# Four zero matmuls behind the first row of a shared projection, and z transposes and spread products moved to other rows, in an eight-core Hyena and attention layer

## The chip, the cores and the metric

The kernel runs on eight cores of one Trainium2 chip, one program on all of them. The metric is the device time in microseconds of the slowest core. The engines are named as the profile names them: PE is TensorE (its weight loads are PEld), ACT is ScalarE, DVE is VectorE, POOL is GpSimd, and SP issues the DMAs.

## The reference, cut to what matters

One layer of an encoder trunk is applied to a prompt of 1024 tokens and a sample of 256 tokens, so 1280 columns in all, with 1024 features each.

```python
xn = _rmsnorm(x, attn_norm_w)
proj = xn @ w_in
hy, q_lat, kv_lat, k_rope = ...          # columns of proj
# inside _hyena, with hy = 3 x 512 columns:
x0, x1, v = jnp.split(_short_conv(hy, conv_w, conv_b), HY_STREAMS, axis=-1)
h = jnp.sin(freq * (z @ filt_w1 + filt_b1))
h = jnp.sin(freq * (h @ filt_w2 + filt_b2))
h = h @ filt_w3
zz = v * x1                              # convolved with the filters h, plus a bias
```

Latent attention, an output projection, an MLP and a gated embedding follow; the change leaves all of them alone.

## The kernel before, in words

Every core computes the x1 and v columns of the projection for all 1280 tokens ("shared"), since the long convolution needs them all; the rest is split over the cores by tokens.

The shared projection has eight column blocks of 128, numbered i = 0 to 7: even i is a block of x1, odd i the block of v that goes with it. Its contraction over 1024 features is cut into eight rows k = 0 to 7 of 128. To keep float32 accuracy on a reduced-precision product, each operand is split into a high and a low half: ACT makes the high one (`XH` from `xraw`, `wh` from the weight tile `ring`), DVE the low one (`XL`, `wl`). `products(i, k, ...)` issues nine matmuls: three pairs of halves times three chunks of columns (512, 512, 256). "A row" below is these nine.

The order on PE is written out by hand. `warm_up` multiplies zeros of a tile `warm` (320 columns, a result that nobody reads) while the first inputs come. `shared_first` runs blocks 0 and 1 together, row by row, because the rows of x arrive by DMA one after the other. `shared(i, aside)` runs one block for all eight k. A dictionary `aside` names small work that is issued after the row k:

- `filter_layer` multiplies the implicit filter's layers (`feat` and `hst` by `fw`); layer 0 waits for the DMA of `fw`.
- `spread_rx` spreads the reciprocal norms (a diagonal tile `xdiag`) over the partitions, part 0 for 1024 tokens, part 1 for the last 256; ACT's `rx_copy` takes them to `RX`.
- `turn_z(c, g)` transposes the product z (`zc`) of channel block c, in three groups g; ACT's `z_out` takes them to `ZT`.
- `own_sums` adds up the squares `sqo` of the core's own columns; `own_turn` turns the reciprocal root `rxo` that comes of it.

Four engines follow their own programs in order. On ACT the stretch in question reads: `filter_turns(1, ...)`, `filter_sine(1)`, `rx_copy(0)`, the squares `sqo`, `split(3)` (the high half `wh` of block 3), `rx_copy(1)`, and then for each block i the split of block i + 3, `middle(i)` (the short convolution's middle tap, into `x1c` or `zc`), and in blocks 2, 4 and 6 the `z_out`s. On DVE it reads: `argument(1)`, the mask of `hst`, `low(3)` (the low half `wl` of block 3), a wait for both copies of `RX`, and then for each block `normed(i)` (`uraw` = products times `RX`), `low(i + 3)`, `sides(i)` (the outer taps, and for odd i the product z). After `sides(3)` it takes the sums of `own_sums` from PSUM, and ACT's root and a DVE reciprocal make `rxo`. POOL halves `sqo` in three additions behind ACT's squares. SP loads the weight tiles `wz`: from block 4 on, the load of block i waits until `low(i - 2)` has read its buffer, and ahead of block 7's SP also waits for `own_sums` and loads `wkvr`.

A block's products wait for its `wh` and its `wl`; `turn_z(0, 0)` waits for the first z; `turn_z(0, 2)` for the `z_out` of the first group; `own_turn` waits for `rxo`.

Of the kernel before, what the change touches and what calls it, by code (L numbers as in the profile page):

```python
# [98 lines left out]
def build(nc, A, OUT):  # L99
    with ExitStack() as ctx:  # L100
# [158 lines left out]
        def bank(k, n=BANK):  # L259
            return ps[:, k * BANK:k * BANK + n]  # L260
# [4 lines left out]
        def cols(t, k, n):  # L265

            return t[:, k * n:(k + 1) * n]
# [111 lines left out]
        def filter_bank(layer, n):  # L379

            return bank(3 + n if layer else 6 + n % 2)
# [146 lines left out]
        def _(pe):  # L528
            mm = nc.tensor.matmul

            def filter_layer(layer, n):

                w, h, rows = (fw1, feat, 64) if layer == 0 else (fw2, fhid, P)
                if layer == 0:
                    pe.wait_ge(filt_in, 48)
                    if n == 2:
                        pe.wait_ge(filt_lin, 1)
                else:
                    pe.wait_ge(filt_sin, 1)
                    pe.wait_ge(raw_ev, 2)  # L540
                mm(filter_bank(layer, n)[0:rows, :], w[:, :], h[0:w.shape[0], n * BANK:(n + 1) * BANK],
                   start=True, stop=True).then_inc(filt_mm, 1)

            def spread_rx(part):

                if part == 0:
                    pe.wait_ge(xdiag_ready, TT)
                    pe.wait_ge(filt_lin, 3)
                    for n in range(2):
                        ins = mm(bank(6 + n), ones[:, :], cols(xdiag, n, BANK), start=True, stop=True)  # L550
                else:
                    pe.wait_ge(rx_cp, 1)
                    ins = mm(bank(6, LS), ones[:, :], xdiag[:, LP:T], start=True, stop=True)
                ins.then_inc(rx_mm, 1)
# [14 lines left out]
            def products(i, k, first, last):  # L569

                for w, x, ready in ((wh, XH, x_hi), (wh, XL, x_lo), (wl, XH, w_lo)):
                    if first and w is wh:
                        pe.wait_ge(ready, k + 1)
                    if k == 0:
                        pe.wait_ge(w_hi if w is wh else w_lo, i + 1)
                    for a, n in CHUNKS:
                        ins = mm(acc(i)[:, a:a + n], cols(w[i % 3], k, P), x[:, k * T + a:k * T + a + n],  # L577
                                 start=k == 0 and w is wh and x is XH, stop=k == KD - 1 and w is wl)
                if last:
                    ins.then_inc(pz_mm, 1)  # L580

            def warm_up():

                pe.wait_ge(const_ready, 2)
                for n in range(14):
                    mm(bank(7, 2 * KVR), warm[:, 0:P], warm[:, :], start=True, stop=True)

            def shared_first(aside):

                for k in range(KD):  # L590
                    for i in range(2):
                        products(i, k, True, k == KD - 1)
                    if k in aside:
                        aside[k]()

            def shared(i, aside):
                if i < 5:
                    pe.wait_ge(raw_ev, i - 1)
                    if i == 3:
                        pe.wait_ge(filt_lin, 6)  # L600
                else:
                    pe.wait_ge(pz_ev, i - 1)
                for k in range(KD):
                    products(i, k, False, k == KD - 1)
                    if k in aside:
                        aside[k]()

            def turn_z(c, g):

                pe.wait_ge(z_done, c + 1)  # L610
                if c == 0:

                    pe.wait_ge(rx_cp, 2)
                if c == 1:

                    pe.wait_ge(rxot_ready, 1)
                if 3 * c + g >= 2:

                    pe.wait_ge(zt_ev, 3 * c + g - 1)
                a, b = ((0, 4), (4, 8), (8, TT))[g]  # L620
                for t in range(a, b):
                    col = t * P + (t >= LP // P)
                    ins = nc.tensor.transpose(cols(bank(6 + (3 * c + g) % 2), t - a, P), zc[:, col:col + P], ident[:, :])
                ins.then_inc(zt_mm, 1)
# [363 lines left out]
            def second_layer():  # L988
                for j in range(KD):
                    if j % 3 == 0:  # L990
                        group_free(G_MLP2 + j // 3)
                    for q in range(4):
# [5 lines left out]
                            ins = split_part(r, G_MLP2 + j // 3, j % 3, hidden_pair, (k,), KD * q, 4 * KD - 1)  # L998
                        ins.then_inc(ring_used, 1)

            warm_up()
            shared_first({0: lambda: (filter_layer(0, 0), filter_layer(0, 1)), 1: lambda: filter_layer(0, 2)})
            shared(2, {0: lambda: (filter_layer(1, 0), filter_layer(1, 1)), 1: lambda: filter_layer(1, 2),
                       4: lambda: spread_rx(0), 6: lambda: spread_rx(1)})
            shared(3, {7: lambda: turn_z(0, 0)})
            shared(4, {0: lambda: turn_z(0, 1), 2: lambda: turn_z(0, 2), 4: own_sums, 7: own_turn})
            shared(5, {1: lambda: turn_z(1, 0), 3: lambda: turn_z(1, 1), 5: lambda: turn_z(1, 2)})
            shared(6, {})
            shared(7, {1: lambda: turn_z(2, 0), 3: lambda: turn_z(2, 1), 5: lambda: turn_z(2, 2)})
# [1154 lines left out]
```

## Time and profile before

| | us |
|---|---|
| median of 3 runs (lowest to highest) | 487.45 (487.38 to 487.67) |
| the profiled execution's own time | 487.56 |
| its span on the slowest core, core 4 | 485.8 |
| spans of the eight cores | 482.9 to 485.8 |

The span runs from the first to the last instruction of a core. A row of the timeline gives the start, the busy time, the engine, the source line and the operation of a group of like instructions, how many there were, and in brackets how long the engine stood idle before it and which work ended that. A zero matmul stands in the timeline as two instructions: the first fourteen are 28 there. The granted clock is 1.00 at 2.4 GHz and 0.50 at 1.2 GHz.

### The profile page before, as it was taken

The page shows a single profiled execution, that of the slowest core. Times are in us where ns is not written, and L with a number is a line of the kernel's source. Part 1 is how long each engine was busy: PE and PEld are TensorE (multiplying, and loading weights), DVE is VectorE, ACT ScalarE, POOL GpSimd, SP SyncE. Part 2 cuts the span into 40 slices and gives each one's busy share as a digit, 9 for nine tenths or more (in the row PEclk, how much of TensorE's full clock was granted, in tenths as well). Part 3 has the DMA queues.
Part 4 walks back from the last instruction along what each step waited for, and adds up shares of the span by engine and source line. Part 5 has one row for each costly group of instructions (what it writes and reads, how often), then busy time and mean ns, then how long its engine had stood idle before and what let it go on. Part 6 is the DMA issues. An engine that isn't in the chain of part 4 may idle for free. (4 is left out here: it accounts for less than half of the span.)

```text
span 485.8 us, 7449 instructions; the slowest of 8 cores (482.9 to 485.8 us)
## 1 busy us (share of the span) xinstructions
PE 474.3 (98%) x2950; PEld 407.1 (84%) x2950; DVE 334.3 (69%) x420; ACT 258.6 (53%) x444; POOL 112.6 (23%) x81
## 2 busy tenths in 40 slices
PE   8899999999999999999999999999999999999996
PEld 6588688788899975555556999999999999999996
DVE  2470479846426176999898567567999986676766
ACT  4496553422123648788982131346666665555554
POOL 0000130000000133689997210033222322000000
PEclk9899999999999999999999999999999999999999
DMA  8999711202015110000005800319977798788801
GB/s 201 315 292 286 228 61 45 98 1 86 1 54 164 51 43 0 2 0 1 1 1 148 298 2 4 127 46 291 312 249 214 276 289 266 253 256 261 251 32 55
DMA packets 19415, 67.55 MB, mean 139 GB/s; under 512 B 2610, under 2 KB 3731, under 8 KB 19124
## 3 DMA queue, kind: packets, MB, share of 16 engines
q1 hardware_dynamic: 19380, 67.06, 44.2%
q8 instruction: 24, 0.39, 0.3%
q14 instruction: 11, 0.09, 0.1%
HBM read 66.40 MB, written 0.66 MB: 138 GB/s over the span
## 5 line engine op out<-in xcount | busy, mean ns | idle before, releaser
L1535 DVE TENSOR_TENSOR wsl<-ring,wsh 128x1024 fp32r<-128x1024 f32 x69 | 90.6, 1337 | 21.7 <-ACT wsh L1288 21.5
L1288 ACT ACTIVATE wsh<-ring 128x1024 fp32r<-128x1024 f32 x69 | 72.8, 1058 | 36.0 <-PE ps L948 36.0
L947 PE MATMUL ps<-xwp,wsh 128*128 128x320 f32 x256 | 66.5, 347 | 0.0
L947 PE MATMUL ps<-hidp,wsh 128*128 128x320 f32 x256 | 66.1, 346 | 0.0
L948 PE MATMUL ps<-xwp,wsl 128*128 128x160 f32 x256 | 60.4, 236 | 0.0
L948 PE MATMUL ps<-hidp,wsl 128*128 128x160 f32 x256 | 60.4, 236 | 0.0
L1457 POOL TENSOR_TENSOR Y<-Y,prod 128x512 f32<-128x512 f32 (+1 forms) x30 | 50.3, 1689 | 7.6 <-DVE prod L1535 5.7
L577 PE MATMUL ps<-XH,wh 128*128 128x512 f32 (+1 forms) x192 | 50.4, 371 | 0.3 <-ACT wh L1110 0.3
L948 PEld LDWEIGHTS ps<-xwp,wsl 128*128 128x128 f32 x256 | 48.9, 191 | 0.0
L948 PEld LDWEIGHTS ps<-hidp,wsl 128*128 128x128 f32 x256 | 48.9, 191 | 0.0
L577 PE MATMUL ps<-XL,wh 128*128 128x512 f32 (+1 forms) x192 | 48.3, 360 | 0.0
L577 PE MATMUL ps<-XH,wl 128*128 128x512 f32 (+1 forms) x192 | 48.1, 359 | 0.0
L947 PEld LDWEIGHTS ps<-xwp,wsh 128*128 128x128 f32 x256 | 48.0, 188 | 0.0
L947 PEld LDWEIGHTS ps<-hidp,wsh 128*128 128x128 f32 x256 | 48.0, 188 | 0.0
L577 PEld LDWEIGHTS ps<-XH,wh 128*128 128x128 f32 x192 | 32.2, 190 | 9.6 <-issue 4.6
L577 PEld LDWEIGHTS ps<-XH,wl 128*128 128x128 f32 x192 | 32.1, 189 | 5.8
L577 PEld LDWEIGHTS ps<-XL,wh 128*128 128x128 f32 x192 | 32.1, 190 | 5.7
L1457 POOL TENSOR_TENSOR hidp<-hq,hidp 128x480 fp32r<-128x480 f32 (+1 forms) x11 | 18.3, 1662 | 46.7 <-ACT hidp L1410 46.7
L1454 POOL TENSOR_TENSOR kvr<-kvms,half 128x10 f32<-128x10 f32 x1 | 2.0, 1968 | 101.6 <-DVE kvms L1541 101.6
L1535 DVE TENSOR_TENSOR prod<-ps,turned 128x1024 f32<-128x1024 f32 x20 | 24.0, 1218 | 2.0 <-PE ps L731 0.9
L1535 DVE TENSOR_TENSOR uraw<-ps,RX 128x1024 f32<-128x1024 f32 (+1 forms) x10 | 7.8, 821 | 22.9 <-PE ps L577 22.4
L1276 ACT ACTIVATE PT<-ps 128x1024 f32<-128x1024 f32 x8 | 8.2, 1022 | 24.9 <-PE ps L873 24.9
(255 smaller groups left out, 975.3 us busy)
## 6 DMA issues: line engine op xcount, KB each, us to landing
ring<-ring SPq DMA_DIRECT2D x81, 512.0 KB, 5.6
xraw<-xT SPq DMA_DIRECT2D x8, 640.0 KB, 13.3
xtok<-xtok SPq DMA_DIRECT2D x10, 512.0 KB, 6.9
ring<-wz SPq DMA_DIRECT2D x8, 512.0 KB, 8.5
early<-ring SPq DMA_DIRECT2D x3, 512.0 KB, 6.0
wql<-wql SPq DMA_DIRECT2D x1, 1024.0 KB, 5.7
plew<-plew SPq DMA_DIRECT2D x1, 1024.0 KB, 13.1
fmask<-mask SPq DMA_DIRECT2D x2, 384.0 KB, 11.7
```

Of the source, the lines that this page charges most:

```text
L577: ins = mm(acc(i)[:, a:a + n], cols(w[i % 3], k, P), x[:, k * T + a:k * T + a + n], start=k == 0 and w is wh and x is XH, stop=k == KD - 1 ...
L947: mm(out, cols(wsh[i % SPLIT], k, P), moving, start=k0 + k == 0, stop=k0 + k == last)
L948: ins = mm(out[:, 0:TO], cols(wsl[i % SPLIT], k, P), moving[:, 0:TO], start=False, stop=k0 + k == last, skip_group_check=True)
L1276: fn(PT[h % 2][:, :], ps[:, b * BANK:(b + 2) * BANK], ACT.Exp).then_inc(s_exp, 1)
L1288: fn(wsh[i % SPLIT][:, :], raw_tile(r)[:, :], ACT.Copy).then_inc(ws_hi, 1)
L1454: G.tensor_tensor(out, x, exponent, ALU.pow).then_inc(done, 1)
L1457: return G.tensor_tensor(out, a, b, op)
L1535: return V_.tensor_tensor(out, a, b, op)
```

## The change

`warm_up` takes a count. The first call is as before (14); a second one issues four zero matmuls after row 0 of blocks 0 and 1 and ahead of the first filter layer. `spread_rx(0)` goes from behind row 4 of block 2 to behind row 6, and `spread_rx(1)` from behind row 6 to behind row 7. `turn_z(0, 0)` goes from behind row 7 of block 3 to behind row 0 of block 4, `turn_z(0, 1)` from row 0 of block 4 to row 2, `turn_z(0, 2)` from row 2 to row 3, `own_sums` from row 4 to row 5; `own_turn` stays behind row 7 of block 4. Nothing changes on the other engines.

```diff
-            def warm_up():
+            def warm_up(count):
 
                 pe.wait_ge(const_ready, 2)
-                for n in range(14):
+                for n in range(count):
                     mm(bank(7, 2 * KVR), warm[:, 0:P], warm[:, :], start=True, stop=True)
...
-            warm_up()
-            shared_first({0: lambda: (filter_layer(0, 0), filter_layer(0, 1)), 1: lambda: filter_layer(0, 2)})
+            warm_up(14)
+            shared_first({0: lambda: (warm_up(4), filter_layer(0, 0), filter_layer(0, 1)), 1: lambda: filter_layer(0, 2)})
             shared(2, {0: lambda: (filter_layer(1, 0), filter_layer(1, 1)), 1: lambda: filter_layer(1, 2),
-                       4: lambda: spread_rx(0), 6: lambda: spread_rx(1)})
-            shared(3, {7: lambda: turn_z(0, 0)})
-            shared(4, {0: lambda: turn_z(0, 1), 2: lambda: turn_z(0, 2), 4: own_sums, 7: own_turn})
+                       6: lambda: spread_rx(0), 7: lambda: spread_rx(1)})
+            shared(3, {})
+            shared(4, {0: lambda: turn_z(0, 0), 2: lambda: turn_z(0, 1), 3: lambda: turn_z(0, 2), 5: own_sums, 7: own_turn})
```

## Rows read from the trace of the kernel before

**Rows 1.** The page, part 1: busy us (share of the span) xinstructions

```profile
PE 474.3 (98%) x2950; PEld 407.1 (84%) x2950; DVE 334.3 (69%) x420; ACT 258.6 (53%) x444; POOL 112.6 (23%) x81
```

**Rows 2.** Spans and mean granted clocks of the cores

```profile
core 3: 482.9 us, clock 1.000
core 4: 485.8 us, clock 0.996
...
core 6: 483.1 us, clock 0.998
core 7: 484.2 us, clock 0.998
```

**Rows 3.** Timeline of core 4, 0 to 26 us

```profile
4.02 5.98 PEld L586 LDWEIGHTS ps<-warm 128*128 128x128 f32 x22 [0.20 <-issue]
...
13.78 0.76 PE L577 MATMUL ps<-XH,wl 128*128 128x512 f32 x3
...
16.42 2.20 PE L541 MATMUL ps<-feat,fw 33*64 33x512 f32 x4 [1.89 <-DMA fw<-fw]
...
18.55 1.44 PE L577 MATMUL ps<-XH,wh 128*128 128x512 f32 x3
...
24.52 0.84 PE L577 MATMUL ps<-XH,wh 128*128 128x512 f32 x3
```

**Rows 4.** Windows of core 4: busy us of each engine, granted clock, DMA share, GB/s

```profile
18.00:21.30 3.30, 3.30 (x9) 2.26 (x9) 1.53 (x1) 2.92 (x4) 0.00 (x0) 0.50 1.01 340
```

**Rows 5.** Timeline of core 0, the first filter layer

```profile
16.38 2.06 PE L541 MATMUL ps<-feat,fw 33*64 33x512 f32 x4 [1.34 <-DMA fw<-fw]
```

**Rows 6.** Timeline of core 5, the first filter layer

```profile
16.34 1.93 PE L541 MATMUL ps<-feat,fw 33*64 33x512 f32 x4 [0.82 <-DMA fw<-fw]
```

**Rows 7.** Timeline of core 7, 12 to 23 us

```profile
12.22 0.82 PE L577 MATMUL ps<-XH,wh 128*128 128x512 f32 x3 [1.64 <-ACT wh L1110]
...
16.14 1.93 PE L541 MATMUL ps<-feat,fw 33*64 33x512 f32 x4
...
18.00 0.85 PE L577 MATMUL ps<-XH,wh 128*128 128x512 f32 x3
...
22.72 0.85 PE L577 MATMUL ps<-XH,wh 128*128 128x512 f32 x3
```

**Rows 8.** Timeline of core 4, 57 to 97 us, all engines

```profile
57.88 1.88 PE L550 MATMUL ps<-xdiag,ones 128*128 128x512 f32 x4
...
59.83 1.01 ACT L1115 ACTIVATE RX<-ps 128x1024 f32<-128x1024 f32 x1
60.74 1.28 ACT L1324 ACTIVATE sqo<-xo 128x1312 f32<-128x1312 f32 x1
61.93 1.05 ACT L1110 ACTIVATE wh<-ring 128x1024 fp32r<-128x1024 f32 x1
...
63.01 1.78 DVE L1535 TENSOR_TENSOR wl<-ring,wh 128x1024 fp32r<-128x1024 f32 x1 [1.29 <-ACT wh L1110]
...
64.72 2.59 DVE L1535 TENSOR_TENSOR uraw<-raw,RX 128x1024 f32<-128x1024 f32 x2
...
65.28 0.75 PE L577 MATMUL ps<-XH,wh 128*128 128x512 f32 x3
...
67.04 0.75 PE L577 MATMUL ps<-XH,wh 128*128 128x512 f32 x3
...
79.92 0.66 PE L623 MATMUL ps<-ident,zc 128*128 128x128 f32 x4 [0.40 <-DVE zc L1535]
...
86.81 1.05 ACT L1110 ACTIVATE wh<-ring 128x1024 fp32r<-128x1024 f32 x1
...
88.11 1.46 ACT L1136 ACTIVATE zc<-uraw,prm 128x1281 f32<-128x1281 f32 x1 [0.25 <-DVE uraw L1535]
...
94.93 1.18 DVE L1549 RECIPROCAL rxo<-rxo 128x164 f32<-128x164 f32 x1 [0.41 <-ACT rxo L1280]
...
96.16 0.38 PE L566 MATMUL ps<-ones,rxo 1*128 1x1 f32 x2 [0.62 <-DVE rxo L1549]
```

## The prediction

> **What bounds the kernel now.** I read the page first: PE is busy for 98% of the span [rows 1], so what matters is the order of PE's own work and its few waits. Then the spans of the cores: they lie between 482.9 and 485.8, and the slowest, core 4, is also one whose mean granted clock is lowest [rows 2]. The timeline shows why. On core 4 row 0 of blocks 0 and 1 runs out at about 14.4 (the last three products start at 13.78, and three take 0.59, a third of a row), PE waits 1.89 for the filter's weights, and only then runs the filter layer and row 1 [rows 3]. Two microseconds after it starts again the clock is at its lower level, 1.2 GHz, from 18.0 to 21.3 [rows 4]. Core 0 waited 1.34 at the same place [rows 5] and fell in the same way; core 5 waited 0.82 [rows 6] and did not. Core 7 did not wait here at all; it had waited 1.64 ahead of row 0, and it did not fall either [rows 7].
>
> From row 2 of blocks 0 and 1 on, the cores run alike: the span minus the start of row 2 is 485.8 − 24.52 = 461.3 on core 4 [rows 2, 3] and 484.2 − 22.72 = 461.5 on core 7 [rows 2, 7]. So what a core loses before row 2 stands in its span in full, and what is lost after row 2 is lost by all eight.
>
> Behind row 2 the stretch that the change touches has PE and DVE in step. `spread_rx(0)` starts at 57.88, and from there a chain runs through ACT's copy of RX, `sqo`, the high half `wh` of block 3, DVE's low half, `uraw` and the rounds of `middle` and `sides` to the reciprocal at 94.93 and `own_turn` at 96.16 [rows 8]. Each link starts within about 0.1 of the end of the one ahead (RX at 59.83 behind a spread that ends at 59.76, `wh` at 61.93 behind `sqo`, `wl` at 63.01 behind `wh`, `uraw` at 64.72 behind `wl`). PE waits at both places where it meets this chain: 0.40 for the first z, 0.62 for `rxo` [rows 8]. So here the chain, not PE, sets the end, and it begins with PE's spread products.
>
> **The change, part by part.**
>
> The zeros. 22 zero passes took 5.98, so 0.272 each [rows 3]; four matmuls are eight passes, 2.17. On core 4 they fill the wait: row 0 ends at 14.4, the zeros at 16.5, the weights are there at 16.42. From there core 7 shows what an undisturbed core needs: 1.86 from the filter layer to row 1 and 4.72 from row 1 to row 2 [rows 7]. That puts core 4's row 2 at 23.1 instead of 24.52: 1.4 gained. It needs the clock to hold, since its row 1 took 5.97 and its filter layer 2.13 [rows 3], so a fall costs 5.97 − 4.72 + 2.13 − 1.86 = 1.5. But core 7 has no wait to fill: PE goes from row 0 into the filter layer at once at 16.14 [rows 7]. It gets 2.17 later, and with it its span, 484.2 + 2.17 = 486.4 [rows 2]. Core 7 is then the slowest, 0.6 above core 4 before. Core 6, also without a wait there, comes to 483.1 + 2.17 = 485.3 [rows 2]. So the zeros gain nothing on the slowest core: **+0.6**. If arrivals on the cores fall otherwise in the timed runs, the latest row 0 decides; with core 5's wait of 0.82 on the latest core, 0.8 less is added, so −0.2 to +0.6.
>
> The spread products. They start two rows later. A row takes 67.04 − 65.28 = 1.76 [rows 8], so `spread_rx(0)` starts at 57.88 + 3.52 = 61.40. It did not wait before, so nothing is won by the later place. Everything behind it on ACT moves too, because ACT takes its program in order: `rx_copy(0)`, `sqo`, `split(3)`, `rx_copy(1)`. `wh` of block 3 ends at 62.98 + 3.52 = 66.50 and DVE's `wl` at 64.79 + 3.52 = 68.31 [rows 8]. POOL's additions on `sqo` move by the same 3.52, so they lie beside the same DVE work as before. `spread_rx(1)`, one row later, is done at about 65.3 and its copy by 66.9, ahead of `wl`: it costs nothing, covered by the wait for `wl`.
>
> PE comes to block 3 at 65.28 as before and now stands: 1.3 for `wh`, then after two sets of three products 0.6 for `wl`, together 1.9. This isn't added, since what counts is the next meeting with the chain. The first z comes at 79.92 + 3.52 = 83.44; PE, with block 4's row 0 done ahead of it, is there at about 83.2: a wait of some 0.3 where 0.40 was. `rxo` then comes 3.52 later, and `own_turn` starts at 99.7 instead of 96.16 [rows 8]. From spread to `own_turn` PE had 96.16 − 57.88 − 1.02 = 37.3 of work and now has two rows less, 33.7; its waits sum to 38.3 − 33.7 = 4.5, of which some 2.4 are left at `own_turn`. All cores meet this: **+3.5**. A bound below would need slack in the chain; the links above show some 0.1 each, and I keep 3.0 as the low end.
>
> The transposes and sums. Number and size stay; they are costed at nothing, hidden in PE's waits. What could hurt is what queues behind them: ACT's copy of the third z group stands ahead of the split of block 6 (86.81) and of `middle(3)` (88.11) [rows 8]. In the new order `turn_z(0, 2)` comes at about 89.6 and that split at about 90.3, again 3.5 later, so the chain gets no further delay. `own_sums` comes at about 93.4 to 93.7 and is wanted at 97.7. SP's loads of `wkvr` and of block 7's weights wait for it and go out some 3.8 later; the split of block 7 then lies 0.3 later against a `middle(4)` that it precedes by about 2 us: nothing.
>
> The clock. `own_turn` now has a wait of 2.4 on every core, and the rows have falls behind waits of 1.34 and 1.89 [rows 3, 5], none behind 0.82 [rows 6] and none behind core 7's 1.64 [rows 7]. The wait is longer than all of these, so I take a fall, at the 1.5 of core 4: **+1.5**. The bounds: 0, if no core falls; 0.4, if only a core like core 6 does (1.1 behind core 7, plus 1.5); and 2.7, if the slowest core falls also behind the 1.9 at block 3, which makes PE about 1.2 late at the first z (1.5 less the 0.3 that it waits there), a delay that the third z group's copy hands on to the chain. The Trainium skill (TensorE: Matmul & The Clock Gate, HAM oscillation) speaks against my term: by its rule the clock falls back only when matmuls pause for longer than any wait here, and the sum would be without the 1.5. No run shown bears that out, as core 0 fell behind 1.34.
>
> The profiled execution took 487.56 with a span of 485.8, so 1.76 lie around the span; it is 0.1 above the median. The sum: 487.56 + 0.6 + 3.5 + 1.5 = 493.2, and I say 493.1, since part of the delay may fall in with the noise of arrivals.
>
> **The rivals.**
>
> The clock holds behind the new waits. For it: core 7's 1.64 without a fall. Against it: cores 0 and 4. Time: 487.56 + 0.6 + 3.5 = 491.7.
>
> The clock falls twice on the slowest core, at block 3 and at `own_turn`. For it: two waits of 1.3 and 0.6 close together. Time: 487.56 + 0.6 + 3.5 + 2.7 = 494.4.
>
> The spread's delay is absorbed, and the kernel gets faster: if ACT and DVE can make up for the late copy of RX, say because block 3's halves do not hang on it, `own_turn` stays at 96.16, and if the slowest core is one that falls today, 1.4 is gained: 486.1. It decides once more than about 2.1 of the 3.5 is absorbed on such a core. Against it: the 0.40 and 0.62 that PE waits for this chain today.
>
> The zeros don't hold the clock on cores 0 and 4. Then core 4's row 2 is at 24.6, below core 7's 22.72 + 2.17 = 24.9: the end is as forecast.
>
> Absorbed in full, with core 7 the slowest: 488.2, no change.
>
> **How the numbers follow.** One fall's worth on the slowest core 0.55 (493.1, its own range 492.3 to 493.8); no fall 0.25 (491.7); two falls 0.08 (494.4); part of the delay absorbed, still slower, 0.05 (488.5 to 490.9); faster 0.04 (486.1); no change 0.03. A difference of 0.2% is about what a measurement of this kernel can tell from none. So faster 0.04, same 0.03, slower 0.93. The range: low end 490.9, no fall with arrivals that take 0.8 off; high end 494.5, two falls.
>
> **What would show each step.** Right: L541's wait gone on core 4, no lower clock between 16 and 22, and row 2 on core 7 some 2.2 later. `wh` of block 3 ends about 8.6 after the start of a `spread_rx` placed two rows earlier (so at some 66 to 67 on the slowest core), PE waits about 1.3 and 0.6 at L577 behind the spread, and the wait at L566 grows from 0.62 to about 2.4, with the granted clock at its lower level behind it. Wrong: a wait at L566 that stays under 1, or a clock of 1.00 from 95 to 110 on the slowest core.

## The result, and the profile after

The changed kernel takes 493.38 us (median, 492.51 to 495.31) where the kernel before, beside it on the same chip, took 487.41: a ratio of 1.013, 95% interval 1.0099 to 1.0162. It is slower by about 6 us, and the 493.1 that was forecast lies 0.3 away. The profiled execution took 493.43 with a span of 491.6. Two of the sum's terms were wrong in size all the same, in opposite directions. Some executions of any of these kernels are in a slower state; all times and ratios here and below are of the fast ones.

First the cores, as in [rows 2]: all eight are longer than the slowest before.

```profile
core 0: 491.5 us, clock 0.993
core 1: 489.3 us, clock 0.996
...
core 3: 491.2 us, clock 0.993
core 4: 491.6 us, clock 0.993
core 5: 490.5 us, clock 0.996
...
core 7: 489.4 us, clock 0.996
```

The start, on core 4, which answers to [rows 3] (timeline: start, length, engine, line, operation, and in brackets the wait ahead of it):

```profile
14.60 0.74 PE L577 MATMUL ps<-XH,wl 128*128 128x512 f32 x3
15.18 2.31 PE L586 MATMUL ps<-warm 128*128 128x320 f32 x8
17.42 1.93 PE L541 MATMUL ps<-feat,fw 33*64 33x512 f32 x4
19.28 0.85 PE L577 MATMUL ps<-XH,wh 128*128 128x512 f32 x3
...
23.98 0.73 PE L577 MATMUL ps<-XH,wh 128*128 128x512 f32 x2
```

And on core 7, which answers to [rows 7]:

```profile
14.43 2.31 PE L586 MATMUL ps<-warm 128*128 128x320 f32 x8
16.68 1.93 PE L541 MATMUL ps<-feat,fw 33*64 33x512 f32 x4
18.53 0.85 PE L577 MATMUL ps<-XH,wh 128*128 128x512 f32 x3
...
23.24 0.85 PE L577 MATMUL ps<-XH,wh 128*128 128x512 f32 x3
```

The wait at L541 is gone (on all eight cores), the filter layer takes 1.93 instead of 2.20, and row 2 starts at 23.98 on core 4 instead of 24.52. On core 7 row 0 ended at about 14.4 instead of 16.1, so its row 2 is 0.5 later, not 2.2.

Now the chain of [rows 8], core 4:

```profile
60.86 1.88 PE L550 MATMUL ps<-xdiag,ones 128*128 128x512 f32 x4
...
62.78 1.03 ACT L1115 ACTIVATE RX<-ps 128x1024 f32<-128x1024 f32 x1 [3.39 <-PE ps L550]
63.70 1.29 ACT L1324 ACTIVATE sqo<-xo 128x1312 f32<-128x1312 f32 x1
64.89 1.05 ACT L1110 ACTIVATE wh<-ring 128x1024 fp32r<-128x1024 f32 x1
...
65.96 1.77 DVE L1535 TENSOR_TENSOR wl<-ring,wh 128x1024 fp32r<-128x1024 f32 x1 [4.78 <-ACT wh L1110]
...
66.08 0.81 PE L577 MATMUL ps<-XH,wh 128*128 128x512 f32 x3 [1.16 <-ACT wh L1110]
...
67.65 2.59 DVE L1535 TENSOR_TENSOR uraw<-raw,RX 128x1024 f32<-128x1024 f32 x2
...
97.86 1.18 DVE L1549 RECIPROCAL rxo<-rxo 128x164 f32<-128x164 f32 x1 [0.41 <-ACT rxo L1280]
...
99.10 0.58 PE L566 MATMUL ps<-ones,rxo 1*128 1x1 f32 x2 [2.40 <-DVE rxo L1549]
```

Every link hangs on the one ahead as before: DVE stands 4.78 for `wh`, and `own_turn` comes 99.10 − 60.86 = 38.24 behind the spread (before 38.28). Counted from row 2 it comes at 75.12 instead of 71.64 [rows 3, 8]: 3.48 later. PE's waits of 1.16 and 0.3 at block 3 win nothing back, and the one at L566 grew from 0.62 to 2.40.

Last the clock, in windows (busy time of each engine; the third figure from the end is the granted clock). Core 4 at the start, where [rows 4] showed 0.50, and behind `own_turn`:

```profile
98.90:105.70 6.80, 6.60 (x20) 5.54 (x21) 5.50 (x7) 1.75 (x2) 0.00 (x0) 0.52 0.01 2
14.00:22.00 8.00, 8.00 (x34) 5.10 (x33) 3.65 (x3) 5.53 (x5) 0.00 (x0) 1.00 1.01 337
```

Core 5 behind `own_turn`:

```profile
100.95:104.30 3.35, 3.35 (x11) 2.73 (x11) 2.96 (x4) 1.53 (x2) 0.00 (x0) 0.52 0.00 0
```

All eight cores of this execution go to the lower level, 1.2 GHz, at the new wait. On five it begins more than 1 behind `own_turn` and lasts as on core 5. On cores 0, 3 and 4, the three slowest, it begins earlier, inside the wait on 0 and 3 and right at its end on 4, and lasts twice as long. A window of core 0, whose `own_turn` starts at 99.13, lies inside its wait:

```profile
98.80:99.10 0.30, 0.00 (x0) 0.00 (x0) 0.28 (x1) 0.00 (x0) 0.00 (x0) 0.50 0.42 164
```

What the fall costs shows in the start of `turn_z(1, 0)`, the next group of transposes. On core 4, before:

```profile
100.22 0.60 PE L623 MATMUL ps<-ident,zc 128*128 128x128 f32 x4
```

On core 4, after:

```profile
106.18 0.60 PE L623 MATMUL ps<-ident,zc 128*128 128x128 f32 x4
```

And on core 5, after:

```profile
99.37 0.38 PE L566 MATMUL ps<-ones,rxo 1*128 1x1 f32 x2 [2.39 <-DVE rxo L1549]
...
104.97 0.60 PE L623 MATMUL ps<-ident,zc 128*128 128x128 f32 x4
```

It comes 7.08 behind `own_turn` on core 4 and 5.60 behind it on core 5. Where the clock holds (the filled wait, below) it is 4.07. So the fall costs 3.0 on core 4 and 1.5 on core 5. From `turn_z(1, 0)` to the end nothing changes: 491.6 − 106.18 = 385.4 on core 4, before 485.8 − 100.22 = 385.6, so the later loads on SP cost nothing. For core 4: 485.8 − 0.54 + 3.48 + 3.0 = 491.7, and the span is 491.6. The other executions have no kept trace, but their spans differ more: in the one of 492.51 the slowest core has 490.7 at a mean clock of 0.995, as the five here, and the shortest 488.0 at 0.999, as in the filled run, so there probably not every core fell.

### The profile page after: what moved, and what is told of

Read it like the earlier page. It is cut to its first block and busy times, and to the rows that moved or that the text cites. A ratio compares the mean times of both kernels' runs of the same rounds, so it can differ in the third digit from the quotient of the medians.

```text
span 491.6 us, 7465 instructions; the slowest of 8 cores (489.3 to 491.6 us)
## 1 busy us (share of the span) xinstructions
PE 479.4 (98%) x2958; PEld 410.7 (84%) x2958; DVE 334.2 (68%) x420; ACT 259.0 (53%) x444; POOL 112.6 (23%) x81
```

## The experiments

My theory: the late spread products move a chain without slack by their two rows, and the wait that this leaves at `own_turn` costs a fall of the clock on top. The rivals: the zeros make the slowest core later; the transposes' new rows matter; the clock plays no part. All ratios are to the kernel before, run beside each on the same chip. "Fell" means a stretch at the lower granted clock that begins at a wait or soon behind it.

**The zeros alone.**

```
-  shared_first({0: lambda: (filter_layer(0, 0), filter_layer(0, 1)), 1: lambda: filter_layer(0, 2)})
+  shared_first({0: lambda: (warm_up(4), filter_layer(0, 0), filter_layer(0, 1)), 1: lambda: filter_layer(0, 2)})
```

> Kernel before with the four zero matmuls alone. The chain theory (the late spread products and the clock behind own_turn make the loss): no loss of the 5.9 us here, between -0.8 and +0.6 us of the kernel before; PE's wait for the filter weights and the lower clock at 18 to 21 us are gone, row 1 starts about 2.2 us later on cores that did not wait, and L566 waits 0.6 us as before. The rival that the zeros cost their own length on the core that decides: +2 us.

487.51, ratio 0.9996 (0.9981 to 1.0011): no difference. No core fell; the waits at L623 and L566 are 0.40 and 0.63 as before. The timeline of core 6, the slowest:

```profile
15.25 0.74 PE L577 MATMUL ps<-XH,wl 128*128 128x512 f32 x3
15.83 2.31 PE L586 MATMUL ps<-warm 128*128 128x320 f32 x8
18.08 1.93 PE L541 MATMUL ps<-feat,fw 33*64 33x512 f32 x4
...
24.64 0.85 PE L577 MATMUL ps<-XH,wh 128*128 128x512 f32 x3
```

Row 2 now comes 8.8 behind the end of row 0 on every core (24.64 − 15.83 here, 23.98 − 15.18 and 23.24 − 14.43 in the changed kernel). Before, core 4's came 10.1 behind, because it waited and fell. The late core loses what the fallen core wins.

**The moves alone.**

```
-  4: lambda: spread_rx(0), 6: lambda: spread_rx(1)
+  6: lambda: spread_rx(0), 7: lambda: spread_rx(1)
...
-  shared(3, {7: lambda: turn_z(0, 0)})
-  shared(4, {0: lambda: turn_z(0, 1), 2: lambda: turn_z(0, 2), 4: own_sums, 7: own_turn})
+  shared(3, {})
+  shared(4, {0: lambda: turn_z(0, 0), 2: lambda: turn_z(0, 1), 3: lambda: turn_z(0, 2), 5: own_sums, 7: own_turn})
```

> Kernel before with all the moves and no zeros. The chain theory: +5 to +6 us (3.5 by the chain, 1.4 to 2.9 by the lower clock behind own_turn), L566 waits 2.4 us. The rival that the zeros are the cost: under +1 us.

492.38, ratio 1.0105 (1.0089 to 1.0121). `own_turn` comes 38.25 behind the spread on core 4, the wait at L566 is 2.4 on all cores, and seven of them fell. Core 0 didn't; its timeline has the same wait:

```profile
97.42 0.38 PE L566 MATMUL ps<-ones,rxo 1*128 1x1 f32 x2 [2.38 <-DVE rxo L1549]
```

and its window behind it a granted clock of 1.00:

```profile
97.00:101.00 4.00, 3.58 (x20) 3.09 (x21) 3.14 (x5) 2.40 (x2) 0.00 (x0) 1.00 0.09 38
```

So the moves carry most of the loss, perhaps all of it, as the interval overlaps that of the changed kernel, and a wait of this length doesn't always bring a fall.

**The spread products alone.**

```
-  4: lambda: spread_rx(0), 6: lambda: spread_rx(1)
+  6: lambda: spread_rx(0), 7: lambda: spread_rx(1)
```

> Kernel before with the spread products moved alone. The chain theory: own_turn comes 3.5 us later relative to row 2 of the first blocks, as in the changed kernel; the same 4.5 us of waits, now about 1.5 at block 3, 2 at turn_z (L623) and 0.9 at L566; time +3.5 us if the clock holds behind these shorter waits, up to +6 if it falls. The rival that the later transposes and sums delay rxo: no change, within 0.5 us.

492.91, ratio 1.0115 (1.009 to 1.014). With the transposes in their old rows PE meets the chain earlier, at the first z. The timeline of core 4:

```profile
58.47 1.88 PE L550 MATMUL ps<-xdiag,ones 128*128 128x512 f32 x4
...
63.68 0.81 PE L577 MATMUL ps<-XH,wh 128*128 128x512 f32 x3 [1.16 <-ACT wh L1110]
...
80.45 0.66 PE L623 MATMUL ps<-ident,zc 128*128 128x128 f32 x4 [1.89 <-DVE zc L1535]
...
97.87 0.38 PE L566 MATMUL ps<-ones,rxo 1*128 1x1 f32 x2 [0.24 <-DVE rxo L1549]
```

Seven cores fell behind this wait, which makes the later transposes late and with them ACT, which copies the third z group ahead of `middle(3)`:

```profile
89.84 1.45 ACT L1136 ACTIVATE zc<-uraw,prm 128x1281 f32<-128x1281 f32 x1
```

That is 31.37 behind the spread instead of 30.23 [rows 8], and `own_turn` comes 39.40 behind it; on core 0, which didn't fall, 38.22. So the spread's two rows alone lose about as much as all the moves. Not all of it lies behind row 2: without the zeros four cores of this execution also fell at the start. Behind row 2 core 4 takes 487.4 − 21.59 = 465.8, 4.5 more than before [rows 2, 3], where the changed kernel's takes 491.6 − 23.98 = 467.7 and its core 5 490.5 − 24.28 = 466.2. The place of the transposes decides where PE stands, and so what a fall costs.

**The transposes and sums alone.**

```
-  shared(3, {7: lambda: turn_z(0, 0)})
-  shared(4, {0: lambda: turn_z(0, 1), 2: lambda: turn_z(0, 2), 4: own_sums, 7: own_turn})
+  shared(3, {})
+  shared(4, {0: lambda: turn_z(0, 0), 2: lambda: turn_z(0, 1), 3: lambda: turn_z(0, 2), 5: own_sums, 7: own_turn})
```

> Kernel before with the transposes and own_sums moved alone. The chain theory: own_turn at the same time relative to row 2, the 0.4 us wait at L623 gone and L566's wait 1.0 instead of 0.6 us; time within 0.3 us of the kernel before. The rival that the later transposes and sums delay rxo: +1 us or more, with the reciprocal of rxo later.

489.70, ratio 1.0047 (1.0033 to 1.0061): more than I expected, with a wait of 2.0 at L566, and seven cores fell. `own_turn` comes 96.63 − 57.60 = 39.03 behind the spread on core 4, 0.75 more than before. The timeline of core 4, all engines, shows the place:

```profile
86.95 0.38 PE L623 MATMUL ps<-ident,zc 128*128 128x128 f32 x2
...
87.37 0.38 ACT L1143 ACTIVATE ZT<-ps 128x256 f32<-128x256 f32 x1 [1.35 <-PE ps L623]
87.65 1.05 ACT L1110 ACTIVATE wh<-ring 128x1024 fp32r<-128x1024 f32 x1
...
88.60 1.45 ACT L1136 ACTIVATE zc<-uraw,prm 128x1281 f32<-128x1281 f32 x1
```

ACT stands 1.35 for the third z group, and `middle(3)`, which the chain needs, is queued behind that copy: 31.00 behind the spread (88.60 − 57.60) instead of 30.23 [rows 8].

**The same, with that copy behind `middle(3)`** in ACT's program:

```
- for g in range(3):
+ for g in range(2 if i == 2 else 3):
...
+ z_out(0, 2)      # behind middle(3)
```

> The run with the transposes and own_sums moved alone, with one edit on ScalarE: the copy of the third z group comes behind middle(3) instead of ahead of the split of block 6. If that copy is what made the chain 0.8 us longer there: own_turn again 38.3 us after spread_rx(0), a wait of about 1.2 us at L566 instead of 2.0, fewer or no cores at the lower clock behind it, and a time 0.8 to 2.3 us below that run, near the kernel before. If the delay came through own_sums: own_turn stays 39.05 us after the spread, and the time stays.

487.86, ratio 1.0007 (0.9984 to 1.003). The timeline of core 4, whose spread starts at 54.76:

```profile
83.07 1.05 ACT L1110 ACTIVATE wh<-ring 128x1024 fp32r<-128x1024 f32 x1
...
85.00 1.47 ACT L1136 ACTIVATE zc<-uraw,prm 128x1281 f32<-128x1281 f32 x1 [0.87 <-DVE uraw L1536]
...
86.37 0.36 ACT L1143 ACTIVATE ZT<-ps 128x256 f32<-128x256 f32 x1
...
93.06 0.38 PE L566 MATMUL ps<-ones,rxo 1*128 1x1 f32 x2 [1.28 <-DVE rxo L1550]
```

`middle(3)` is back at 30.24 and `own_turn` at 38.30, and no core fell behind the 1.24 to 1.28 that is left at L566. That shows the copy as the cause of the delay.

**One row instead of two.**

```
-  4: lambda: spread_rx(0), 6: lambda: spread_rx(1)
+  5: lambda: spread_rx(0), 6: lambda: spread_rx(1)
```

> Kernel before with spread_rx(0) one row later instead of two (behind row 5), nothing else moved, no zeros. If each row of delay goes through the chain in full: own_turn 1.8 us later after row 2 of the first blocks, about 2 us of wait at L623 (the transposes stay where they were), time +1.8 us with the clock held and +3.3 us where it falls. If the chain has slack for a row: under +0.5 us.

489.72, ratio 1.0062 (1.0037 to 1.0086), about half of the loss of two rows for half of their delay. On core 4, which didn't fall, `own_turn` comes 38.28 behind the spread, and the span less the start of row 2 is 463.0 where it was 461.3 [rows 2, 3]: 1.7, one row. The first z waits 1.9 on all cores, as in the run of the spread alone, but only cores 0 and 3 fell behind it.

**The wait at `own_turn` filled with zeros**, everything else as in the changed kernel:

```
- 7: own_turn
+ 7: lambda: (warm_up(4, 6), own_turn())   # 6: a free PSUM bank
```

> Changed kernel with four more zero matmuls (2.2 us, into a free PSUM bank) ahead of own_turn, so that PE works through its 2.4 us wait there. If the clock is a term of its own: no lower clock behind own_turn, the spread products still cost their 3.5 us, and the time is 1.5 to 2.9 us below the changed kernel: about 490.8 us, +3.3 us on the kernel before. If the waits alone are the loss and the lower clock costs nothing on top: no change against the changed kernel, +5.9 us on the kernel before.

490.95, ratio 1.0079 (1.006 to 1.0098) where the changed kernel has 1.013 (1.0099 to 1.0162): about 2.5 less. The timeline of core 4:

```profile
96.54 2.31 PE L586 MATMUL ps<-warm 128*128 128x320 f32 x8
99.10 0.38 PE L566 MATMUL ps<-ones,rxo 1*128 1x1 f32 x2 [0.25 <-DVE rxo L1549]
...
103.17 0.60 PE L623 MATMUL ps<-ident,zc 128*128 128x128 f32 x4
```

and its window there:

```profile
96.00:108.00 12.00, 11.75 (x62) 9.51 (x62) 8.52 (x9) 3.72 (x5) 0.00 (x0) 1.00 0.13 52
```

`own_turn` starts at the same 99.10 and no core fell. Behind row 2, which is at 23.98 again, core 4 takes 488.6 − 23.98 = 464.6, 3.3 more than before [rows 2, 3]: what is left is the chain's delay. So the fall, and not the wait, is the second part of the loss.

**The opposite direction: the chain earlier.** ACT makes `split(3)` ahead of one part of the filter and copies RX ahead of `sqo`, DVE makes `low(3)` first, `spread_rx(1)` stands a row earlier; zeros as in the change, then two of them, then none.

```
- 4: lambda: spread_rx(0), 6: lambda: spread_rx(1)
+ 4: lambda: spread_rx(0), 5: lambda: spread_rx(1)
...
+ split(3)         # ACT: ahead of filter_sine(1)
+ rx_copy(1)       # ACT: ahead of sqo
+ low(3)           # DVE: behind argument(1)
```

> The other direction: kernel before with the four zeros, the chain made earlier (ScalarE splits block 3 ahead of the filter's sine and squares sqo behind both RX copies, VectorE's low half of block 3 ahead of the mask, spread_rx(1) behind row 5). The chain theory: uraw of block 0 starts about 2.3 us earlier after row 2, the waits at L623 (0.4) and L566 (0.6) are gone, time 1.0 us below the kernel with the zeros alone, about -0.2% on the kernel before. If PE's waits there come from elsewhere: no change.

> As the run before with two zeros instead of four. Two zeros are 1.1 us shorter: on a slowest core that does not wait for the filter weights the time falls by 1.1 us, if two are enough to hold the clock on the cores that do wait; if they are not, some core falls and loses 1.5 us, and the time is that of four zeros or above, with a wider spread from run to run.

> The early chain with no zeros ahead of the first filter layer. If two zeros only add their 1.1 us on the slowest core: 484.4 us. If they hold the clock on cores that wait for the filter weights: some cores fall at 18 us in the trace, the time is that of two zeros or up to 1 us above it, with a wider spread from run to run, and still about 1 us below the kernel before.

486.41, 485.42 and 486.43; ratios 0.9987 (0.9973 to 1.0001), 0.9966 (0.995 to 0.9982) and 0.9968 (0.9945 to 0.9991). The timeline with two zeros, on core 6, the slowest:

```profile
23.42 0.85 PE L577 MATMUL ps<-XH,wh 128*128 128x512 f32 x3
...
60.87 0.39 ACT L1115 ACTIVATE RX<-ps 128x256 f32<-128x256 f32 x1 [1.12 <-PE ps L553]
...
61.29 1.56 DVE L1535 TENSOR_TENSOR uraw<-raw,RX 128x1024 f32<-128x1024 f32 x2 [0.66 <-ACT RX L1115]
...
94.08 0.38 PE L566 MATMUL ps<-ones,rxo 1*128 1x1 f32 x2 [0.26 <-DVE rxo L1549]
```

`uraw` starts 37.87 behind row 2 instead of 40.20 [rows 3, 8], `own_turn` 70.66 instead of 71.64, and the wait at the first z is gone. With two zeros the kernel is faster than the one before by 0.2 to 0.5%; with four the interval still holds 1. Which number of zeros is best stays open: the three intervals overlap. Without zeros cores 3 and 4 fell at 18 to 21; with two or four, none.

## Why the prediction came out as it did

**The chain: right.** +3.5 was forecast, 3.48 is there, and the distance from spread to `own_turn` is 38.2 to 38.3 in every run with the old order on ACT and DVE in which the third z copy is in time (the runs with the early chain have 37.3). On the way there the waits at block 3 were 1.16 and 0.3, not 1.3 and 0.6, and the first z waited 0 to 0.15, not 0.3; none of these enters the sum, and the 2.4 at L566 is as forecast.

**The zeros: the first step that failed.** "Core 7 is then the slowest, 0.6 above core 4 before" took core 7's late row 0 as a property of that core. It belonged to that execution: in the next one core 7's row 0 ended 1.7 earlier. The prediction allowed for other arrivals, but with −0.2 as the low end. What holds is the distance of 8.8 from the end of row 0 to row 2, so the latest arrival decides, whichever core has it. It measures nothing on the whole (0.9996), and −0.54 on core 4 of the profiled execution.

**The clock: the term that was mis-sized.** That a fall follows was right, on all eight cores. The reason given, that the wait is longer than those behind which cores had fallen, is weaker than that: core 0 of the run with the moves alone kept its clock behind the same 2.4. The price was read from core 4's fall at the start, 1.5 (it came 1.6 behind the end of the wait [rows 3, 4], not two microseconds). That is the price on five cores. On the three slowest the fall began inside the wait or at its end and cost 2.9 to 3.0, and the slowest set the time of that execution. So −0.5 + 3.5 + 3.0 stands where I had 0.6 + 3.5 + 1.5, and the nearness of the total is in part luck: two errors of about 1.1 and 1.5 that largely cancel. The rival in which the clock holds didn't come true here; filled with zeros its case came out at 490.95 for the 491.7 that it gave, nearer still with its +0.6 left out. The Trainium skill (TensorE: Matmul & The Clock Gate, HAM oscillation), by which a fall needs a longer pause of the matmuls than any here, disagrees with this trace: eight of eight cores fell behind 2.4. The measurement decides.

**The transposes and sums: right sum, narrower reason.** They cost nothing in the changed kernel: `own_turn` is 38.24 behind the spread. That holds because the chain is late there too. Beside an early spread the same rows put the z copy ahead of `middle(3)` and cost 0.75 plus a fall.

## What to carry to other kernels

Where a chain over several engines sets the end, find the instruction that begins it and count its links: without slack, each row by which its head is delayed comes out at the end, while PE's filler work only moves the place of the wait. Then ask what the wait does to the clock behind it, and price that on the slowest core. Work queued in order on another engine, such as a copy ahead of a link of the chain, couples edits that look independent, so moves that are made together need a run each as well.

## What the runs showed of the hardware

The length of a wait alone doesn't tell whether the clock falls. Behind 2.4 at L566 8 of 8 cores fell in the changed kernel and 7 of 8 with the moves alone; behind 2.0 (2.2 on one core) 7 of 8; behind 1.9 at L623 7 of 8 with the spread two rows later, but 2 of 8 with one row; behind 1.24 to 1.28 none. At the first filter layer the order of lengths is no guide at all: in the run with the moves alone a core fell behind 0.82 (with 0.60 and 0.27 a little earlier), in that with the spread alone another behind 0.80 (with 0.38 earlier), while the prediction's core 5 held behind 0.82 [rows 6] and a core of the run with the copy moved held behind 1.60. What decides between equal waits wasn't found. Zero products in the wait held the clock on every core in all runs that had them, at L541 and at L566.
